# A four-quad recurrence: VectorE's operations reordered, and the next quad's key projection interleaved with this quad's small products

**Profile.** The page is one execution under the profiler, slowest core; times in us unless marked ns, Lnnn a source line. Parts: engine busy times, 40 slices in busy tenths (PEclk is TensorE's granted clock), DMA queues, the critical chain, the costliest instruction groups (busy, mean ns, idle before and its releaser), DMA issues.

```text
span 2363.9 us, 41980 instructions
## 1 busy us (share of the span) xinstructions
PE 2122.3 (90%) x18130; PEld 1485.9 (63%) x18130; DVE 1119.3 (47%) x2007; ACT 693.6 (29%) x1057; POOL 221.3 (9%) x104
## 2 busy tenths in 40 slices
PE   7968796878989999988989999989899999699995
PEld 5364645464436889765668888868555677466663
DVE  4444444443757555344567775163455643511113
ACT  2322232221231222254343332252244622411111
POOL 0020202020000000000124344420000000000001
PEclk9999899999989999999999999999999999799997
DMA  8201010102547565100423332344120132379994
GB/s 259 86 7 51 7 37 21 37 21 84 160 149 239 164 202 184 57 1 15 147 72 89 90 105 80 98 98 109 33 80 19 55 106 94 160 305 413 418 419 187
DMA packets 215537, 293.07 MB, mean 124 GB/s; under 512 B 7304, under 2 KB 191536, under 8 KB 207184
## 3 DMA queue, kind: packets, MB, share of 16 engines
q1 hardware_dynamic: 210784, 274.85, 34.5%
q0 software_dynamic: 2288, 7.44, 1.5%
q10 hardware_dynamic: 2304, 8.39, 0.9%
HBM read 279.84 MB, written 10.81 MB: 123 GB/s over the span
## 4 chain that ended last, share of the span: by engine, by line
PE 75%; DVE 8%; DMA 8%; ACT 4%; issue 4%; SPq 1%; POOL 0%; POOLq 0%; DVEq 0%; ACTq 0%
PE ps L679 12%; PE ps L1151 10%; PE ps L992 8%; PE ps L780 6%; PE ps L960 6%; DMA ring<-in_w_up 6%; PE ps L1182 5%; PE ps L1016 3%; PE ps L1210 3%; PE ps L1358 3%; PE ps L1046 2%; PE ps L873 2%; PE ps L1062 2%; PE ps L1133 2%; DVE arena L2272 2%
## 5 line engine op out<-in xcount | busy, mean ns | idle before, releaser
L679 PE MATMUL ps<-hT,ring 128*128 128x512 f32 (+1 forms) x480 | 212.7, 599 | 3.1 <-ACT hT L1446 2.4
L780 PE MATMUL ps<-arena 64*64 64x64 f32 x6144 | 138.5, 233 | 52.7 <-issue 30.8
L1946 POOL TENSOR_TENSOR w_low<-ring,w_high 128x2048 fp32r<-128x2048 f32 x22 | 102.0, 4637 | 816.4 <-ACT w_high L1690 816.4
L679 PEld LDWEIGHTS ps<-hT,ring 128*128 128x128 f32 (+1 forms) x480 | 89.8, 189 | 120.3 <-issue 117.6
L780 PEld LDWEIGHTS ps<-arena 64*64 64x64 f32 x6144 | 122.7, 144 | 66.7 <-issue 55.8
L1151 PE MATMUL ps<-h_high,w_low 128*128 128x512 f32 x352 | 139.8, 397 | 6.5 <-DVE h_low L2385 6.5
L1151 PE MATMUL ps<-h_low,w_high 128*128 128x512 f32 x352 | 140.2, 398 | 0.0
L1151 PE MATMUL ps<-h_high,w_high 128*128 128x512 f32 x352 | 139.5, 396 | 0.0
L2272 DVE CUSTOM_DVE_ANT_0 arena<-ps,arena 128x256 f32<-128x256 f32 (+3 forms) x160 | 67.0, 468 | 124.6 <-PE ps L1062 124.5
L1358 PE MATMUL ps<-ring,arena 128*64 128x256 f32 x960 | 114.2, 381 | 7.1 <-DMA ring<-in_w_up 7.1
L1476 ACT ACTIVATE arena<-ps 128x512 f32<-128x512 f32 x104 | 61.0, 597 | 195.1 <-PE ps L780 195.1
(11 more groups left out here) (420 smaller groups left out, 4420.8 us busy)
## 6 DMA issues: line engine op xcount, KB each, us to landing
ring<-in_w_in SPq DMA_DIRECT2D x54, 1024.0 KB, 5.4
arena<-in_w_ada SPq DMA_DIRECT2D x80, 512.0 KB, 4.1
arena<-in_w_down SPq DMA_DIRECT2D x32, 1024.0 KB, 9.9
ring<-in_w_gate SPq DMA_DIRECT2D x30, 1024.0 KB, 9.5
ring<-in_w_up SPq DMA_DIRECT2D x30, 1024.0 KB, 10.2
ring<-in_w_up SPq DMA_DIRECT2D x44, 512.0 KB, 4.5
ring<-in_w_down SPq DMA_DIRECT2D x8, 1024.0 KB, 5.0
y_scratch<-arena ACTq DMA_DIRECT2D x16, 512.0 KB, 7.3
```

Of the source, the lines that this page charges most:

```text
L679: mm = pe.matmul(dst, w[:, k, hf * P:hf * P + width], rhs(k), start=(start and k == 0), stop=(stop and k == kts - 1))
L780: mm = pe.matmul(ps[o, bank + s, c % 4 * C:c % 4 * C + C], tmp[s][l][r, cc], eye64[r] if x is eye64 else tmp[s][x][r, cc], start=(i == 0), ...
L1946: pool.tensor_tensor(W_LOW[:, slot_, :], ring[:, slot_, :], W_HIGH[:, j % 2, :].bitcast(F32), ALU.subtract).then_inc(w_low, 1)
```

**Timings so far.**

| what | value |
|---|---|
| median of three runs | 2362.18 us |
| the profiled execution's own time | 2365.7 us |
| its span | 2363.9 us |
| granted TensorE clock, mean | 0.964 |
| TensorE busy (matmul) | 2122.3 us (90%) |
| VectorE busy | 1119.3 us (47%) |
| ScalarE busy | 693.6 us (29%) |
| quads of the recurrence, starts of their key halves | 185.1, 305.9 and 426.9 us for the second to the fourth |
| TensorE busy from 305.9 to 426.9 us (third quad) | 95.10 of 121.0 us |

**Task.**

```python
z = z + (z_prev - z) * mu                      # token shift, z = h @ w_in
r, k, v, w_low, a_low, g_low = split(z)
w_log = -softplus(-(w0 + tanh(w_low) @ w2)) - 0.5
decay = exp(-exp(w_log))
a = sigmoid(a0 + a_low @ a2)
k_mod = k * (1.0 + (a - 1.0) * k_a)
kk = heads(k * k_k)
kk = kk / maximum(sqrt(sum(kk * kk)), 1e-12)
def step(state, inp):
    sa = einsum('bhvk,bhk->bhv', state, aa_t)          # aa = -kk
    state = state * w_t + sa[..., None] * bb_t + v_t[..., None] * k_t   # bb = kk * a
    return state, einsum('bhvk,bhk->bhv', state, r_t)
bonus = sum(r_h * k_h * r_k) * v_h
```

**Patch.** The order of `JOBS` changes: `tbh` and `tat` go ahead of `bonus`, and the rest of the front is reordered. VectorE works on the two key halves first, then the decay scan, then all operands that need only keys, decay and rate; the r half and `bonus` come after that, the v half last. ScalarE scales the two key halves ahead of the sigmoids. The key halves of quads 1, 2 and 3 are no longer projected at the quad's start: a generator, `first_halves`, gives out their 16 matmul calls (two instructions each) two at a time behind each product of the previous quad's levels, so that the first eight products have them all.

```diff
--- before.py
+++ after.py
@@ -107,9 +107,10 @@
 GATE_BANKS, OUT_BANKS = (1, 3), (0, 2, 4, 5)
 
 
-JOBS = [("lora", 0, "A"), ("lora", 1, "A"), ("ssq", 0, "D"), ("ssq", 1, "D"), ("bonus", 0, "D"), ("bonus", 1, "D")]
-FRONT = [("tv", "A"), ("ab", "D"), ("tbh", "A"), ("abT", "D"), ("tat", "A"), ("akT", "D"), ("tkh", "A"), ("rbT", "D"),
-         ("T1", "A"), ("rkT", "D")]
+JOBS = [("lora", 0, "A"), ("lora", 1, "A"), ("ssq", 0, "D"), ("ssq", 1, "D")]
+JOBS += [(n, g, "A") for n in ("tbh", "tat") for g in range(2)]
+JOBS += [("bonus", 0, "D"), ("bonus", 1, "D")]
+FRONT = [("tv", "A"), ("ab", "D"), ("tkh", "A"), ("abT", "D"), ("T1", "A"), ("akT", "D"), ("rbT", "D"), ("rkT", "D")]
 CHAIN = []
 for _i, _b in enumerate(LEVELS):
     CHAIN += [(f"y{_b}", "A")] + ([(f"T{LEVELS[_i - 1]}", "D")] if _i else [])
@@ -782,12 +783,30 @@
                                                start=(i == 0), stop=(i == len(terms) - 1))
                 return mm
 
-            def product(q, name, terms, after=(), crossed=True):
+            def product(q, name, terms, after=(), crossed=True, between=None):
 
                 for g in range(2):
                     for d in after:
                         await_emptied(q, d, g)
                     job(q, name, g, lambda bank: tiles(bank, g, terms, crossed))
+                if between is not None:
+                    next(between, None)
+                    next(between, None)
+
+            def first_halves(q):
+
+                for part in range(1):
+                    m = slot()
+                    w = ring[:, m % R, :].rearrange("p (k c) -> p k c", c=256)
+                    for hf in range(2):
+                        hh = q * 6 + 2 * part + hf
+                        pe.wait_ge(freed["D"], BEFORE["rkv"]["D"] + hh - 3)
+                        for k in range(KT):
+                            mm = pe.matmul(ps[:, hh % 4, :], w[:, k, hf * P:hf * P + P], hT[:, k, :],
+                                           start=(k == 0), stop=(k == KT - 1))
+                            if k == KT - 1:
+                                mm.then_inc(half_done, 1)
+                            yield
 
             for q in range(4):
                 def projected(m, hf, i):
@@ -798,10 +817,10 @@
                         pe.wait_ge(freed["D"], BEFORE["lora"]["D"] + hh + 1)
                     half(m, hf, hh % 4, h_)
 
-                m = slot()
-                projected(m, 0, 0)
-                projected(m, 1, 1)
                 if q == 0:
+                    m = slot()
+                    projected(m, 0, 0)
+                    projected(m, 1, 1)
                     pe.wait_ge(lora_ready, 1)
                     pe.wait_ge(got_lora, 32)
                 for s in range(2):
@@ -820,40 +839,47 @@
                 m = slot()
                 projected(m, 0, 4)
                 projected(m, 1, 5)
+                pe.wait_ge(chan, 6 * q + 6)
+                product(q, "tbh", [(5, eye64)])
+                product(q, "tat", [(6, eye64)], crossed=False)
                 for s in range(2):
                     pe.wait_ge(chan, 6 * q + 3 + s)
                     job(q, "bonus", s, lambda bank: pe.matmul(ps[:, bank, :], headones, tmp[s][10], start=True, stop=True))
                 pe.wait_ge(freed["D"], BEFORE["rkv"]["D"] + 6 * q + 6)
                 product(q, "tv", [(2, eye64)])
-                pe.wait_ge(chan, 6 * q + 6)
                 product(q, "ab", [(6, 4)])
-                product(q, "tbh", [(5, eye64)])
+                product(q, "tkh", [(3, eye64)])
                 product(q, "abT", [(4, 6)])
-                product(q, "tat", [(6, eye64)], crossed=False)
+                product(q, "T1", [(2, eye64)], after=("ab",))
                 product(q, "akT", [(8, 6)])
-                product(q, "tkh", [(3, eye64)])
                 product(q, "rbT", [(4, 0)])
-                product(q, "T1", [(2, eye64)], after=("ab",))
                 product(q, "rkT", [(8, 0)])
+                between = first_halves(q + 1) if q < 3 else None
                 for li, b in enumerate(LEVELS):
                     before = f"T{LEVELS[li - 1]}" if li else "T1"
                     for g in range(2):
                         pe.wait_ge(maskp, q * 2 * len(LEVELS) + 2 * li + g + 1)
                         await_emptied(q, f"x{LEVELS[li - 1]}" if li else "ab", g)
                         job(q, f"y{b}", g, lambda bank: tiles(bank, g, [(6 if li % 2 == 0 else 8, 2)]))
+                    if between is not None:
+                        next(between, None)
+                        next(between, None)
                     if li:
-                        product(q, before, [(2, eye64)], after=(f"x{LEVELS[li - 1]}",))
+                        product(q, before, [(2, eye64)], after=(f"x{LEVELS[li - 1]}",), between=between)
                     if b != LEVELS[-1]:
-                        product(q, f"x{b}", [(3, 4)], after=(f"y{b}", before))
+                        product(q, f"x{b}", [(3, 4)], after=(f"y{b}", before), between=between)
                     else:
-                        product(q, "w1", [(11, 1)], after=("tv", "akT"))
-                        product(q, f"xT{b}", [(4, 3)], after=(f"y{b}", before), crossed=False)
-                product(q, "sav", [(3, 11)], after=(f"xT{LEVELS[-1]}", "w1"))
-                product(q, "z", [(3, 7)], after=(f"xT{LEVELS[-1]}", "tat"))
-                product(q, "y0", [(2, 12), (1, 13)], after=("sav", "rbT", "rkT"))
-                product(q, "r", [(5, 12)], after=("z",))
-                product(q, "h", [(9, 2), (10, 1)], after=("sav", "tbh", "tkh"))
-                product(q, "g", [(5, 9)], after=("z",))
+                        product(q, "w1", [(11, 1)], after=("tv", "akT"), between=between)
+                        product(q, f"xT{b}", [(4, 3)], after=(f"y{b}", before), crossed=False, between=between)
+                product(q, "sav", [(3, 11)], after=(f"xT{LEVELS[-1]}", "w1"), between=between)
+                product(q, "z", [(3, 7)], after=(f"xT{LEVELS[-1]}", "tat"), between=between)
+                product(q, "y0", [(2, 12), (1, 13)], after=("sav", "rbT", "rkT"), between=between)
+                product(q, "r", [(5, 12)], after=("z",), between=between)
+                product(q, "h", [(9, 2), (10, 1)], after=("sav", "tbh", "tkh"), between=between)
+                product(q, "g", [(5, 9)], after=("z",), between=between)
+                if between is not None:
+                    for _ in between:
+                        pass
 
             if stop < 2:
                 return
@@ -1479,6 +1505,16 @@
                 if q:
                     act.wait_ge(made, NJOBS * q)
                     act.wait_ge(emptD, PER_QUAD["D"] * q)
+                def scale_own(i):
+
+                    part, hf = STREAMED[i // 2], i % 2
+                    act.wait_ge(half_done, 2 * FIRST["rkv"] + q * 6 + i + 1)
+                    o = part * 8 + 2 * q + hf
+                    act.activation(tmp[hf][part], ps[:, (q * 6 + i) % 4, :], ACT.Identity,
+                                   scale=OMU[:, o:o + 1], bias=ZERO).then_inc(scaled, 1)
+
+                scale_own(0)
+                scale_own(1)
                 for s in range(2):
                     j = 2 * q + s
                     made_wait(q, "lora", s)
@@ -1487,16 +1523,6 @@
                     act.wait_ge(act_link, 3 + 2 * q + s + 1)
                     act.activation(tmp[s][4], ps[:, b + 1, :], ACT.Sigmoid, bias=col("a0", j)).then_inc(emptA, 1)
 
-                def scale_own(i):
-
-                    part, hf = STREAMED[i // 2], i % 2
-                    act.wait_ge(half_done, 2 * FIRST["rkv"] + q * 6 + i + 1)
-                    o = part * 8 + 2 * q + hf
-                    act.activation(tmp[hf][part], ps[:, (q * 6 + i) % 4, :], ACT.Identity,
-                                   scale=OMU[:, o:o + 1], bias=ZERO).then_inc(scaled, 1)
-
-                scale_own(0)
-                scale_own(1)
                 act.preload_act_table_set("natural_log_exp_and_others")
                 for s in range(2):
                     act.wait_ge(cum, 2 * q + s + 1)
@@ -1512,7 +1538,7 @@
                 for i in range(3, 6):
                     scale_own(i)
                 act.wait_ge(chan, 6 * q + 6)
-                for name, d in (("tv", 1), ("tbh", 9), ("tat", 7), ("tkh", 10), ("T1", 3)):
+                for name, d in (("tbh", 9), ("tat", 7), ("tv", 1), ("tkh", 10), ("T1", 3)):
                     empty_copied(q, name, lambda g: work(d, g))
                 for b in LEVELS:
                     empty_copied(q, f"y{b}", lambda g: work(4, g))
@@ -2107,19 +2133,18 @@
 
                 for s in range(2):
                     t_ = tmp[s]
-                    dve.wait_ge(emptA, job_emptied(q, JOB_AT["lora", s])[1])
-                    lk.done(dve.tensor_tensor_scan(t_[5], cst("restart"), t_[3], 0.0, ALU.mult, ALU.add))
-                    tt(t_[6], t_[5], t_[3], ALU.subtract).then_inc(cum, 1)
```

(35 more changed lines are left out.)

**Estimate beforehand.** TensorE was taken to bound the recurrence, by turns full, waiting for VectorE, at a low clock, or in hand-overs and issue gaps. The terms 34 + 42 - 24 - 8.5 = 43.5 us off gave 2318 us, range 2300 to 2342.

**Outcome.** Faster: a run takes 1.8% less time than it did.

The changed kernel takes 2322.77 us, median of four runs (2320.89 to 2326.64); the kernel before beside it took 2362.66 us (2360.66 to 2365.3, four runs). The ratio is 0.9824, 95% interval 0.9809 to 0.9839: 39.9 us or 1.8% faster. The profiled execution took 2321.76 us (2365.7 before). On a second occasion the same two kernels took 2317.1 and 2364.2 us, ratio 0.9805 (0.978 to 0.9831), so the two intervals overlap and the gain is about 40 to 47 us.

The account below looks back on a forecast made before the run.

Parts of the forecast that it names:

- The pause between projections and products: Recurrence: TensorE's 5.07 us wait before the first product and about 1.5 us at the square sums go in every quad.
- The clock: First products after the pause: the granted clock of 0.50 goes with the pause, worth about 2 us per quad.
- The size of the reorder: Around the projections: pause, square-sum waits and low clock go, 8.5 us in each of four quads, 34 us.
- What the key projection gives and takes back: Starts of three quads: 42 us freed; behind eight level products 8 us per quad comes back, 24 us.
- Two new waits: Drain at a quad's end, 1.5 us three times; GpSimd's masks before the first level, 1 us four times; 8.5 us together.
- The way to the other side: Inserted matmuls hide nothing, VectorE ends after the projections, both new waits stay: 2371 us; chance of slower 0.03.

**Why the prediction came out right, and which of its terms did not.**

**The cause of the gain.** The kernel got 39.9 us faster, 2362.66 to 2322.77 us, because TensorE, which bounds the recurrence, idles 38.3 us less in it (96.2 to 57.9 us of idle time) and does its unchanged work in 9.2 us less at a higher granted clock (0.95 to 0.98). About 7 us of the 9.2 lie in the first ten products of the four quads; 2.2 us lie in the third quad's first level products, which ran at a granted clock of 0.82 before and 1.00 after. About two thirds of the gain come from the new order of the engines' work around the projections: with that alone the kernel was 33.7 us faster than the kernel before beside it, and its recurrence 30.5 us shorter. About one third comes from the key projection put between the small products: with that alone it was 16.3 us faster, and the recurrence 14.8 us shorter. The two act in different places. Their sum, 50.0 us by the times and 45.3 us in the recurrence, stands beside 39.9 and 47.1 us by the times of two occasions and 47.6 us in the recurrence for the whole change.

**The pause between projections and products** (forecast: about 5 us before the first product and 1.5 us at the square sums go, in each quad). Right. The stretch of the last three halves up to the first product went from 27.55 to 20.69 us in a quad: the 5.07 us of idle time are gone, and the other 1.8 us are the `bonus` sums, which moved behind the first products. The square sums went from 2.4 to 2.9 us to 1.72 us. Both halves of the mechanism were needed: with the first transposes made to wait for the v half, TensorE idled 1.70 us before them again. So 1.7 of the 5.07 us are the transposes that need no v half; the other 3.4 us go with the new order of VectorE's and ScalarE's work, which no run took apart.

**The clock** (forecast: with the pause the low clock goes, 2 us per quad). Right in kind. Before, the pause of 5.07 us was followed by 7.80 us at 0.50 of full speed, the 1.2 GHz level, in the second quad; after, the first 8.4 us of products ran at 1.00, the 2.4 GHz level, with no pause before them. Over the first ten products the granted clock was 0.91, 0.79, 0.91 and 0.77 in the four quads before, and 1.00 in all four after. The Trainium skill says in "TensorE: Matmul & The Clock Gate", Part 1: The HAM clock gate, that "the default state is throttled, and activity releases the throttle"; the traces here agree, with 0.50 behind the pause and 1.00 without it. With the pause of 1.70 us that the moved wait brought back, the first 8.5 to 9 us of products ran at 1.00 in three quads and at 0.81 in the fourth. The size was too large: these ten products and the `bonus` sums among them took 2.8 us more in four quads, 8.3 us of it for `bonus` (four times 2.07 us up to the next product), so the products gained 5.5 us, 1.4 us per quad. Even this is not the clock alone, as the order of the products changed too: in the kernel before, the two quads at 0.79 and 0.77 took 0.2 to 0.9 us longer for them than the two at 0.91.

**The size of the reorder** (forecast: 34 us, from 5, 1.5 and 2 us in each quad). Measured on the stretches it is 31.5 us: 20.3 us for the pauses, 6.9 us for the square sums (4.1 and 1.2 us by the stretches, and the 1.6 us that a low clock at one quad's start took back, counted apart below), 5.5 us for the products of the front, less 1.2 us for the `bonus` sums, which took 7.1 us ahead of the pauses before and 8.3 us among the products after. The term that was mis-sized is the clock's, 8 us forecast and at most 5.5 us measured. The `bonus` sums moved and did not go, and the forecast had not counted on them: it took only the idle 5.07 us of the 6.86 us between projections and products, which was right. The 30.5 us that the recurrence lost with the reorder alone agree.

**What the key projection gives and takes back** (forecast: 42 us freed, 24 us given back as 8 us per quad). 41.8 us left the quads' starts, and the first eight products of the levels got 23.5 us longer. The mean of 8 us per quad was right, in part by luck. The three quads got 9.6, 8.9 and 5.5 us longer there, and 2.2 us of what the third quad was spared is the clock, for which the forecast had no term: its stretch ran at 0.82 before and at 1.00 after. Without that the mean would have been 8.7 us. (With the reorder alone the same stretch ran at 0.90, and at 1.00 in each trace with key matmuls in it, so these may have kept the clock up; no run tried it by itself.) The reason given for the 8 us was half right. The forecast let each place hide 0.7 to 0.9 us; it hid 0.5 to 0.8 us. The idle time of that stretch, 4.5 to 6.5 us per quad, went to 0.3 to 0.4 us, so hardly anything more could be hidden there. It was made of hand-overs of 0.3 to 0.44 us, one per product, and of issue gaps. With the same matmuls behind every second product only, the hand-overs in the free places came back (1.8 to 2.2 us idle per quad) and the issue gaps did not. With one matmul behind each of sixteen products, which also fills the later levels, the ratio to the kernel before was 0.9744 instead of 0.9805 (0.9824 on the first occasion), another 14 us or more by the times. Single traces show 10 to 12 us in the stretches that the matmuls fill, and 6 to 10 us in the whole recurrence.

**Two new waits** (forecast: 1.5 us three times for the drain, the emptying of the last products at a quad's end, 1 us four times for GpSimd's masks, 8.5 us together). This step failed: neither wait was there. TensorE goes on with the `lora` products and the third half, which need nothing of the drain, and the stretch from the quad's end through that half was 8.90 us in two of the three later quads, as in the first; in the other it was 10.54 us, at a granted clock of 0.84. These 1.6 us are a low clock that the forecast did not name. A low clock within this stretch, in one quad each, stands in four of the six traces with the key projection moved and in neither of the two traces with it in place; its cause was not tried. No wait for GpSimd stands before the levels; the first `y` jobs wait for VectorE, 0.2 to 0.4 us.

**The sum.** The forecast had 34 + 42 - 24 - 8.5 = 43.5 us off and 2318 us (2362.18 less 43.5 is 2318.7). By the same terms the traces have 31.5 + 41.8 - 24.2 - 1.6 = 47.5 us, with 0.7 us of the 24.2 in the later products. The recurrence lost 47.6 us in the trace; the kernel lost 39.9 us by the medians. The two profiled executions are 43.9 us apart: the one before is slower than each of the four timed runs of that kernel, the one after is the second fastest of its four. The time lay in the range, but two errors offset each other there: 2.5 us too much for the reorder, and 8.5 us charged for two waits where 1.6 us of low clock came. The way to the other side, in which inserted matmuls hide nothing and VectorE ends late, fell on both conditions: 4.3 to 6.1 us of idle time per quad went where the key matmuls stand, and VectorE was ready 0.8 us before the projections ended.

**Left open.** Issue gaps remain in the last thirteen products of each quad; these products take 120 us in four quads, before and after. In the second quad these products took 33.5 us, in the others 28 to 30.5 us, and the second quad was the longest in the kernel before (31.4 us), with the reorder alone, with the key matmuls alone, and with one key matmul behind each of sixteen products too. No run changed what supplies the instructions, so its cause was not tried.

**What to carry to other kernels.**

Long independent matmuls from the next stage are good filling between short dependent ones, but they hide at most the idle time of the stretch. Add that up first (here 5 us per quad for 14 us of filling), and spread the filling thinly over as many hand-overs as there are. Order a helper engine's work by what the bounding engine reads first, and let the bounding engine begin with what needs the last input least. When a pause is taken away, count only its idle part as gain (here 5.07 of 6.86 us), since the work beside it only moves, and look at the granted clock behind it.

**What the runs showed of the hardware that was not expected.**

The issue gaps of the 64x64 products stand apart by a count of records and not by time: in the last products of the changed kernel's fourth quad,

```profile
484.81 2.35 PE L781 MATMUL ps<-arena 64*64 64x64 f32 x126 [1.14 <-issue]
489.06 0.82 PE L781 MATMUL ps<-arena 64*64 64x64 f32 x36 [1.90 <-issue]
490.19 1.71 PE L781 MATMUL ps<-arena 64*64 64x64 f32 x90 [0.30 <-ACT arena L1502]
494.12 3.60 PE L781 MATMUL ps<-arena 64*64 64x64 f32 x126 [2.23 <-issue]
498.15 0.35 PE L781 MATMUL ps<-arena 64*64 64x64 f32 x8 [0.44 <-issue]
```

126, then 36 + 90 = 126, and then 126 matmul records, each with a weight load beside it, lie between one issue gap and the next, while the gaps start 4.0 to 5.1 us apart. The queue of instructions moved 2.15 MB in 131 packets over the whole kernel, 16.4 KB each. If a packet served 256 matmuls and loads, that would be 64 bytes for each, an estimate; it fits a refill at each gap, but the link is argued and not shown. Where four records of 512 columns follow 64 of the small ones, there is no issue gap at all once the first of them has been put in (0.3 to 0.4 us idle in 24.7 us), and likewise with eight behind 128. With two behind each 64, gaps of 0.16 and 0.41 us were left in the second quad's first eight products.
